# Sample values in two halves, and attention outputs spread over more steps, in a two-layer decoder kernel

## The chip, the cores and the metric

The kernel runs on one core of one Trainium2 chip. The metric is the device time of one execution in microseconds (us), lower is better.

## What is computed

One inference step of a two-layer decoder, in fp32, for a prompt group (16 learned tokens and 512 tokens) and a sample group (8 rows with one new token each and 512 past tokens in a paged cache). Layer 0 has one wide input projection that feeds a pooling mixer and a differential attention of 8 heads; layer 1 is gated linear attention with 4 heads. The change touches layer 0 only. Of it, what matters:

```python
def diff_attn_sample(q, k, v, k_past, v_past, lam):
    ...
    p = jax.nn.softmax(jnp.concatenate([s_past, s_new], axis=-1) * DA_SCALE, axis=-1)
    pd = (p[:, :, 0] - lam * p[:, :, 1]).astype(v.dtype)
    return (jnp.einsum('bhqk,bkhe->bqhe', pd[..., :P], v_past)
            + jnp.einsum('bhqk,bkhe->bqhe', pd[..., P:], v))
...
    o = rms_norm(o, subln_g) * (1.0 - LAMBDA_INIT)
    mix = jnp.concatenate([pool_out * jax.nn.silu(pool_gate),
                           o.reshape(B, T, ATTN_WIDTH) * jax.nn.silu(attn_gate)], axis=-1)
```

The prompt's attention is the same with a causal mask, over 528 queries in five blocks: four of 128 and a tail of 16.

## The kernel before

All activations are held transposed, channels on the 128 partitions and the 536 tokens (528 of the prompt, 8 of the sample group) along the free axis. Every projection is made of **tiles** of 128 output channels, each in two **chunks** (the two halves of the 2048 input channels). One chunk is 48 matmuls on TensorE (PE): fp32 is split into a high and a low part, and each product is made of three. A chunk's weights come by a DMA that SyncE (SP) issues (`wraw`, L426), ScalarE (ACT) rounds them (`whi`, L634), GpSimd (POOL) subtracts (`wlo`, L554), and PE may start. The buffers of `wraw` are two, so SP's load of a chunk waits for POOL's subtraction two chunks earlier.

Layer 0 runs four times through `pair(g)`, g = 0 to 3, one pass for two attention heads (A and B) and two pooling channel groups. Each engine has its own `pair`. A pass has 12 tiles, that is 24 **steps** s = 0 to 23; at each step PE does one chunk and then the small jobs that `PAIR_PLAN[s]` lists, strictly in the order written there:

- `S{t}{h}`: the scores of query block t of head h; DVE (VectorE) takes their maxima (L1420), ACT the exponentials (L726), DVE combines the two softmax maps into `pd` (L1432 to L1435, for the tail block L1439 to L1441 into `probw`).
- `PT{t}{h}`: transposes of these probabilities, evacuated by DVE's `probs_out` (L1448); `O{t}{h}`: the product with the values, evacuated by `output` (L1456). `SS{a}{h}`: sums of squares for the norm of a head, read by ACT in `o_rstd`; `mix_head` applies them on DVE.
- `ST`, `SD`: the sample group's scores and probabilities. The keys of its cache are multiplied on POOL (L575) and summed on DVE (L1469).
- `V0`, `V1`: probabilities times cached values for rows 0 to 3 and 4 to 7 of the sample group, 32 matmuls each. Four buffers `kv` hold the cached values of four rows, so SP fetches rows 4 to 7 (at its step c = 23) only once V0 is done; before that it reads their 16 page numbers, and the fetch is 16 DMAs of 128 KB. The same four buffers hold the keys before.
- `W`: transposes of the gathered result rows `vrow`, which `sample_values` adds to the sample output; then ACT squares it (L782), PE sums it (`SN`), ACT makes the reciprocal root (L785, L787), and `sample_mix` (L1559, L1561) writes the mix.
- `UT` and `PO{j}{a}`: the pooling mixer. `PO` waits for DVE's `window_means` (L1494 to L1504), which makes g + 1 steps of window sums for each of two groups; `pooled_out` (L1554) evacuates it.

All jobs except the scores share two PSUM banks in turn, in the order of the plan: a job waits until the job two places before it has been evacuated. Scores have their own banks.

DVE's order of work per step is written out in its own `pair`: an evacuation of a finished tile, `probs_out`, `output`, maxima and combine of a score block, key sums, and then the single jobs. Every wait in that list holds up all that stands behind it. The same holds for ACT: its split of the next weights, then the exponentials, copies, norms and the `sigmoid` of a gate tile (L685 to L687), which DVE's `gate` (L1396) uses.

Of the kernel before, what the change touches and what calls it, by code (L numbers as in the profile page):

```python
# [19 lines left out]
ALU = mybir.AluOpType  # L20
# [34 lines left out]
class Signal:  # L55
# [27 lines left out]
PAIR_TILES = ["qA", "kA", "qB", "kB", "vA", "gA", "vB", "gB", "u0", "u1", "p0", "p1"]  # L83
PAIR_PLAN = {
# [6 lines left out]
}  # L91

HEAD_LINKS = 14
# [63 lines left out]
def build(nc, A, O, n_both, n_first, n_second):  # L157
# [3 lines left out]
    with ctx:  # L161
# [107 lines left out]
        exp_done = sig("exp_done", ("credit", "a", 1), ("pair", ATTN, PAIRS))  # L269
        pd_ready = sig("pd_ready", ("pair", ATTN, PAIRS))  # L270
        rope_ready = sig("rope_ready", ("pair", ["qA", "kA", "qB", "kB"], PAIRS))
        osq_ready = sig("osq_ready", ("pair", ["A", "B", "s"], PAIRS))
        ro_ready = sig("ro_ready", ("pair", ["A", "B", "s"], PAIRS), ("head", ["o"], GH))
        sigmoid_ready = sig("sigmoid_ready", ("pair", ["gA", "gB", "p0", "p1"], PAIRS), ("head", ["g0", "g1", "g2", "g3"], GH))
        s_qk, s_kout = sem("s_qk"), sem("s_kout")
        s_vout = [sem("s_vout0"), sem("s_vout1")]
# [56 lines left out]
        sall = sb0("sall", [P, NPG, 4 * NB])  # L333
        sprob = sb0("sprob", [4 * NB, 512])
        pds = sb0("pds", [P, 96])
        vrow = sb0("vrow", [P, 4 * P])
# [290 lines left out]
        def _(act):  # L627
# [61 lines left out]
            def pair(g):  # L689
# [56 lines left out]
                for s in range(24):  # L746
                    tile = (s + 2) // 2
                    split(n0 + tile, s % 2, tile % 2)
                    if s == 3:
                        act.wait_ge(*free_d.before("pair", BY_DVE["pair"][0], g))  # L750
                        act.dma_start(spool[:], A["state_pool"][:, :, bass.ds(g * 256, 256)].rearrange("b r c -> (b r) c")).then_inc(s_sg, 16)
                        act.dma_start(pw[:], A["pool_w_0"][bass.ds(g, 1)].rearrange("o (c p) d -> p (o c) d", p=P)).then_inc(s_pw, 16)
                    if s == 5: k_rows(0)
                    if s == 9: k_rows(1)
                    if s == 10: v_rows(0)
                    if s == 12: sigmoid("pair", "gA", n0 + 5, g)
                    if s == 14:
                        v_rows(1)
                        o_square(0)
                    if s == 15: o_rstd(0)  # L760
                    if s == 16: sigmoid("pair", "gB", n0 + 7, g)
                    if 8 <= s < 13: exps(s - 8, 0)
                    if 16 <= s < 21: exps(s - 16, 1)
                    if s == 17:

                        act.wait_ge(*max_ready.at("pair", "s", g))
                        act.activation(sprob[:], sprob[:], ACT.Exp, bias=small2[0:32, 34:35], scale=SCALE, accum_out=small2[0:32, 35:36])
                        act.activation(small2[0:32, 36:37], small2[0:32, 40:41], ACT.Exp, bias=small2[0:32, 34:35], scale=SCALE).then_inc(exp_done.sem, 1)
                    if s == 21:
                        act.wait_ge(*full.at("pair", "UT", g))  # L770
                        act.wait_ge(s_uout, 32 * g + 1)
                        act.copy(utok[0:TB, :], bank_of("pair", "UT")[0:TB, 0:256]).then_inc(s_fa, 1)
                        act.wait_ge(*free_a.at("pair", "UT", g))
                        act.dma_start(pool_prompt[0, :, bass.ds(g * 256, 256)], utok[1:TAIL, :]).then_inc(s_uout, 16)
                        act.dma_start(pool_sample[:, CTX - 1, bass.ds(g * 256, 256)], utok[TAIL:TB, :]).then_inc(s_uout, 16)
                    if s == 22:
                        sigmoid("pair", "p0", n0 + 10, g)
                        o_square(1)
                    if s == 23:
                        o_rstd(1)  # L780
                        act.wait_ge(*free_d.at("pair", "W", g))
                        act.activation(small2[:, 0:16], small[:, 32:48], ACT.Square).then_inc(osq_ready.sem, 1)  # L782
                sigmoid("pair", "p1", n0 + 11, g)
                act.wait_ge(*full.at("pair", "SN", g))
                act.activation(small2[:, 16:32], bank_of("pair", "SN")[:, 0:16], ACT.Ln, scale=1.0 / P, bias=eps).then_inc(s_fa, 1)  # L785
                act.wait_ge(*free_a.at("pair", "SN", g))
                act.activation(small2[:, 16:32], small2[:, 16:32], ACT.Exp, scale=-0.5).then_inc(ro_ready.sem, 1)  # L787

            with act.Fori(0, PAIRS) as g:
                chain.enter(g, PAIR_LINKS_ACT)  # L790
# [190 lines left out]
        def _(pe):  # L981
# [56 lines left out]
            def pair(g):  # L1038
# [15 lines left out]
                def run(op):  # L1054
# [89 lines left out]
                    elif kind == "PO":  # L1144
                        j, a = int(op[2]), int(op[3])
                        pe.wait_ge(s_d, g + 1)
                        pe.wait_ge(s_pw, g * 16 + 16)
                        for k in range(2):
                            last = matmul(out[:, 0:TH], pw[:, k, j * P:(j + 1) * P], ub[:, k, META + a * TH:META + (a + 1) * TH],
                                          start=k == 0, stop=k == 1)  # L1150
                        done(last)
                    elif op[0] == "V":
                        i = int(op[1])
                        if i == 0:
                            pe.wait_ge(*free_d.at("pair", "SD", g))
                        for b in range(KB):
                            pe.wait_ge(s_kv[b], 256 * g + 128 + 64 * (i + 1))
                        for k in range(NPG):
                            for b in range(KB):
                                c = 16 * k + 2 * (KB * i + b)  # L1160
                                last = matmul(out[32 * b:32 * b + 32, 0:2 * P], pds[:, c:c + 32], kv[b][:, k, :],
                                              start=k == 0, stop=k == NPG - 1)
                        done(last)
                    elif op == "W":
                        pe.wait_ge(*free_d.at("pair", "V1", g))
                        for j in range(4):
                            last = transpose(out[:, j * P:(j + 1) * P], vrow[:, j * P:(j + 1) * P])
# [155 lines left out]
        def _(dve):  # L1323
# [65 lines left out]
            def pair(g):  # L1389
# [144 lines left out]

                def value_rows(i):
                    dve.wait_ge(*full.at("pair", f"V{i}", g))
                    dve.tensor_copy(vrow[:, 2 * P * i:2 * P * (i + 1)], bank_of("pair", f"V{i}")[:, 0:2 * P]).then_inc(s_fd, 1)

                def sample_values():

                    dve.wait_ge(*full.at("pair", "W", g))
                    src = bank_of("pair", "W").rearrange("p (i n) -> p i n", i=2)
                    for h in range(2):
                        x = os.rearrange("p (i b h) -> p i b h", i=2, h=2)[:, :, :, h]
                        last = dve.tensor_tensor(x, x, src[:, :, (P + 1) * h:(P + 1) * h + 97:32], ALU.add)
                    last.then_inc(s_fd, 1)

                def pooled_out(j):
# [14 lines left out]
                for s in range(24):  # L1563
# [24 lines left out]
                        evac(n0 + 10 + (s - 21) // 2, (s - 21) // 2, tz[:])  # L1588
                    for hb, s0 in ((0, 8), (1, 16)):
                        t = s - s0  # L1590
                        if 1 <= t <= 3: probs_out(t - 1, hb)
                        if t == 5:
                            probs_out(3, hb)
                            probs_out(4, hb)
                        if 2 <= t <= 4: output(t - 2, hb)
                        if t == 6:
                            output(3, hb)
                            output(4, hb)
                        if t == 3: tail_queries(hb)
                        if 0 <= t <= 4:  # L1600
                            maxima(t, hb)
# [7 lines left out]
                    if s == 16: sample_scores()  # L1609
                    if s == 17: sample_softmax()  # L1610
                    if s == 18: sample_probs()
                    if s == 19: value_rows(0)
                    if s == 21: window_means()
                    if s == 22:
                        value_rows(1)
                        gate("p0", mix[:, 2 * g, :])
                        pooled_out(0)
                    if s == 23:
                        sample_values()
                        mix_head(1)  # L1620
                        gate("p1", mix[:, 2 * g + 1, :])
                        pooled_out(1)
                        sample_mix()


            for g in range(PAIRS):
# [252 lines left out]
```

## Time and profile before

| | us |
|---|---|
| median of 3 runs | 2198.22 |
| lowest and highest | 2195.13, 2209.73 |
| the profiled execution | 2198.22 |
| its span, first to last instruction | 2196.3 |
| PE busy in it | 2028.3 |

The profiled execution is the median one; 1.9 us lie around its span. A pass of `pair` takes 205.7 us in it (the second pass starts at about 243.3 us and the third at 449.5 us from the start of the span), of which 24 chunks at about 6 us are some 146 us. In the timelines each row is one instruction or several merged ones. Matmuls overlap, so a row's end reaches a little into the next. In square brackets stands how long the engine had been idle before the row, and what ended that.

### The profile page before, as it was taken

How to read it: one execution, taken by the hardware profiler on the slowest of the kernel's cores; microseconds unless marked ns; L12 is line 12 of the kernel's file. 1: busy time of each engine (PE TensorE's matmuls, PEld its weight loads, DVE VectorE, ACT ScalarE, POOL GpSimd, SP SyncE). 2: the span in 40 equal slices, each digit the busy share in tenths (PEclk: the TensorE clock that was granted, in tenths of full speed). 3: DMA queues.
4: the chain of work that ended last, by engine and by line, in shares of the span. 5: the costliest groups of instructions: out<-in, count | busy, mean ns of one | idle time of the engine just before them, and what ended most of it. 6: DMA issues, size and time to landing. Idle time of an engine off the chain costs nothing.

```text
span 2196.3 us, 39729 instructions
## 1 busy us (share of the span) xinstructions
PE 2028.3 (92%) x15037; PEld 1874.2 (85%) x15037; DVE 803.1 (37%) x1394; ACT 645.1 (29%) x1158; POOL 816.9 (37%) x369
## 2 busy tenths in 40 slices
PE   4999898989889997999799999998999999969996
PEld 4988798989879886999689779976997799759995
DVE  4255236525542555000640533153225323450004
ACT  5122222222221223212332332243234232432122
POOL 1353226224533444545544113312332132234453
PEclk7999999999999998999899999998999899979997
DMA  6444334434442444332234432443245234442322
GB/s 193 152 141 133 88 112 129 130 87 117 137 120 80 136 130 158 96 95 78 90 90 119 142 116 69 116 144 117 73 130 153 89 90 142 135 147 77 95 76 78
DMA packets 357431, 252.46 MB, mean 115 GB/s; under 512 B 15135, under 2 KB 324784, under 8 KB 356720
## 3 DMA queue, kind: packets, MB, share of 16 engines
q1 hardware_dynamic: 316364, 186.75, 29.9%
q10 hardware_dynamic: 40900, 63.41, 8.7%
q8 instruction: 114, 1.87, 0.4%
q14 instruction: 53, 0.43, 0.1%
HBM read 213.61 MB, written 36.96 MB: 114 GB/s over the span
## 4 chain that ended last, share of the span: by engine, by line
PE 76%; issue 8%; DVE 6%; POOL 4%; DMA 2%; ACT 2%; SPq 1%; ACTq 0%; POOLq 0%; DVEq 0%
PE proj L983 61%; PE scratch L983 9%; PE score L983 4%; DMA qb<-q_sample_rows 2%; POOL wlo L554 2%; PE scratch L986 1%; POOL mix L608 1%; SPq L466 1%; DVE xlo L1344 1%; DVE ek L1730 1%; POOL mix L623 1%; SPq L458 0%; DVE tz L1332 0%; DVE probw L1434 0%; DVE mix L1396 0%
## 5 line engine op out<-in xcount | busy, mean ns | idle before, releaser
L983 PE MATMUL proj<-xhi,wlo 128*128 128x268 f32 x4128 | 1212.7, 294 | 73.7 <-issue 21.9
L983 PE MATMUL proj<-xhi,whi 128*128 128x268 f32 x4128 | 1199.0, 290 | 4.4 <-issue 4.4
L983 PE MATMUL proj<-xlo,whi 128*128 128x268 f32 x4128 | 1200.0, 291 | 0.0
L554 POOL TENSOR_TENSOR wlo<-wraw,whi 128x1024 fp32r<-128x1024 f32 x258 | 624.8, 2431 | 1028.0 <-ACT whi L634 1028.0
L983 PEld LDWEIGHTS proj<-xhi,wlo 128*128 128x128 f32 x4128 | 796.8, 193 | 98.2 <-issue 80.3
L983 PEld LDWEIGHTS proj<-xlo,whi 128*128 128x128 f32 x4128 | 796.3, 193 | 6.4 <-issue 5.4
L983 PEld LDWEIGHTS proj<-xhi,whi 128*128 128x128 f32 x4128 | 793.3, 192 | 0.0
L634 ACT ACTIVATE whi<-wraw 128x1024 fp32r<-128x1024 f32 x258 | 264.5, 1046 | 489.9 <-PE proj L983 338.5
L1332 DVE TENSOR_TENSOR tz<-proj,rstd 128x536 f32<-128x536 f32 x72 | 51.5, 716 | 383.1 <-PE proj L983 382.6
L1640 DVE TENSOR_SCALAR mix<-proj,cols 128x536 f32 x32 | 24.8, 776 | 350.8 <-ACT te L640 177.7
L575 POOL TENSOR_TENSOR kv<-kv,qb 128x1024 f32<-128x1024 f32 x32 | 78.6, 2462 | 101.3 <-DMA qb<-q_sample_rows 51.2
L726 ACT ACTIVATE probw<-score,small 128x128 f32<-128x128 f32 (+3 forms) x64 | 33.2, 524 | 118.2 <-DVE small L1421 118.2
L564 POOL TENSOR_TENSOR acc<-acc,te 128x536 f32<-128x536 f32 x16 | 21.5, 1347 | 101.7 <-ACT te L640 101.7
L983 PE MATMUL score<-sst,qd 128*8 128x512 f32 x128 | 57.6, 593 | 0.0
L640 ACT ACTIVATE tz<-proj 128x536 f32<-128x536 f32 x16 | 9.9, 619 | 158.3 <-PE proj L983 158.3
L640 ACT ACTIVATE te<-proj 128x536 f32<-128x536 f32 x16 | 9.9, 619 | 151.8 <-PE proj L983 151.8
L1765 DVE SCALAR_TENSOR_TENSOR sst<-vb,gk,sst 128x512 f32<-128x512 f32 x64 | 47.5, 801 | 8.4 <-ACT sst L896 7.5
L564 POOL TENSOR_TENSOR acc<-acc,tz 128x536 f32<-128x536 f32 x14 | 18.8, 1344 | 82.5 <-ACT tz L640 82.5
L983 PE MATMUL scratch<-gv,kd 128*128 128x512 f32 (+1 forms) x80 | 46.9, 707 | 2.7 <-ACT og L876 2.7
L1645 DVE TENSOR_TENSOR mix<-mix,rstd 128x536 f32<-128x536 f32 x32 | 43.2, 1379 | 6.6 <-ACT rstd L646 6.6
L983 PEld LDWEIGHTS score<-sst,qd 128*8 128x8 f32 x128 | 10.2, 89 | 39.9 <-issue 36.3
L1406 DVE TENSOR_TENSOR te<-scratch,first 128x268 f32<-128x268 f32 x32 | 13.8, 433 | 82.2 <-PE scratch L983 82.2
(260 smaller groups left out, 1809.5 us busy)
## 6 DMA issues: line engine op xcount, KB each, us to landing
wraw<-in_w_in SPq DMA_DIRECT2D x192, 512.0 KB, 4.0
wraw<-in_w_out SPq DMA_DIRECT2D x64, 512.0 KB, 4.0
kv<-in_cache_k SPq DMA_DIRECT2D x128, 128.0 KB, 2.5
kv<-in_cache_v SPq DMA_DIRECT2D x128, 128.0 KB, 2.5
sst<-in_state_gla ACTq DMA_DIRECT2D x32, 512.0 KB, 5.2
out<-sst ACTq DMA_DIRECT2D x32, 512.0 KB, 3.3
hbuf<-h_residual ACTq DMA_DIRECT2D x2, 4288.0 KB, 14.8
vb<-v_sample_rows ACTq DMA_DIRECT2D x32, 256.0 KB, 5.5
```

What stands on the lines that cost most here:

```text
L466: sp.dma_start(kv[b % KB][:, pg, :], src[pg]).then_inc(s_kv[b % KB], 16)
L554: pool.tensor_tensor(wlo[:, slot, :, 0:width], wraw[:, kc, :, 0:width], whi[:, slot, :, 0:width].bitcast(F32), ALU.subtract).then_inc(s_lo, 1)
L564: pool.tensor_tensor(acc[:], acc[:], sq_of[j], ALU.add).then_inc(s_acc, 1)
L575: pool.tensor_tensor(kv[b % KB][:], kv[b % KB][:], qb[b % KB][:, None, :].to_broadcast([P, NPG, 2 * P]), ALU.mult).then_inc(s_prod, 1)
L608: pool.tensor_tensor(mix[:, k, :], mix[:, k, :], hbuf[:, k, :], ALU.add).then_inc(s_hn, 1)
L634: act.activation(whi[:, 2 * par + kc, :, 0:width], wraw[:, kc, :, 0:width], ACT.Copy).then_inc(s_hi, 1)
L726: last = act.activation(prob[:, m, 0:n], score2[:, m, 0:n], ACT.Exp, bias=small[:, 2 + m:3 + m], scale=SCALE, accum_out=small[:, 4 + m:5 + m])
L983: return pe.matmul(out, lhsT, rhs, start=start, stop=stop, skip_group_check=True)
L1332: dve.tensor_tensor(dst, src, rstd[:], ALU.mult).then_inc(s_evac, 1)
L1640: dve.tensor_scalar(dst, proj[(n0 + par) % 2][:, :, 0:TH], gain, None, ALU.mult).then_inc(s_evac, 1)
L1645: dve.tensor_tensor(mix[:, k, :], mix[:, k, :], rstdf, ALU.mult).then_inc(s_yt, 1)
L1765: last = dve.scalar_tensor_tensor(out=sst[i][:, j, :], in0=vb[i][:], scalar=gk[:, j, TP + b:TP + b + 1], in1=sst[i][:, j, :], op0=ALU.mult ...
```

## The change

It does four things, all within `pair` of layer 0.

1. **PE's plan.** PT3 of both heads moves one step earlier (A: 13 to 12, B: 21 to 20), ahead of O2 and the score block S4; O4 stays one step behind O3 as PT4 is taken alone: PT4 and O3 share a step (13, 21), O4 comes in the next (14, 22). At steps 9 and 10 PT0A and PT1A, O0A go ahead of S1A and S2A.
2. **The sample group's values.** `W` (four transposes at step 23) is split into `W0` (two transposes, step 20) and `W1` (step 22). `V1` moves from step 22 to step 21. `vrow` shrinks to half and is used twice. On DVE `value_rows(1)` moves from step 22 to step 21, ahead of `window_means`; `sample_values` becomes two calls at steps 20 and 22.
3. **The end of the pass.** `SN` goes from the last job of step 23 to its first. ACT squares the sample output at step 22 ahead of head B's, and takes SN's root before head B's; `sample_mix` becomes DVE's first job of step 23 in place of its last. The gate's `sigmoid("p1")` is now ACT's last job.
4. **DVE's evacuations** follow the plan: `probs_out(3)` at t = 4, `probs_out(4)` and `output(3)` at t = 5, `output(4)` at t = 6.

SP's program, and with it every fetch, is as before.

```diff
-    8: "RK0B RK1B S0A", 9: "KT0B KT1B S1A PT0A", 10: "VT0A VT1A S2A PT1A O0A", 11: "PT2A O1A S3A",
-    12: "O2A S4A", 13: "PT3A PT4A", 14: "O3A O4A VT0B VT1B", 15: "SS0A SS1A",
+    8: "RK0B RK1B S0A", 9: "KT0B KT1B PT0A S1A", 10: "VT0A VT1A PT1A O0A S2A", 11: "PT2A O1A S3A",
+    12: "PT3A O2A S4A", 13: "PT4A O3A", 14: "O4A VT0B VT1B", 15: "SS0A SS1A",
     16: "S0B SG ST", 17: "PT0B S1B", 18: "PT1B O0B S2B SD", 19: "PT2B O1B S3B V0",
-    20: "O2B S4B UT", 21: "PT3B PT4B", 22: "O3B O4B V1 PO00 PO01",
-    23: "W SS0B SS1B PO10 PO11 SN",
+    20: "PT3B O2B S4B W0 UT", 21: "PT4B O3B V1", 22: "O4B W1 PO00 PO01",
+    23: "SN SS0B SS1B PO10 PO11",
...
                     if s == 22:
                         sigmoid("pair", "p0", n0 + 10, g)
+                        act.wait_ge(*free_d.at("pair", "W1", g))
+                        act.activation(small2[:, 0:16], small[:, 32:48], ACT.Square).then_inc(osq_ready.sem, 1)
                         o_square(1)
                     if s == 23:
+                        act.wait_ge(*full.at("pair", "SN", g))
+                        act.activation(small2[:, 16:32], bank_of("pair", "SN")[:, 0:16], ACT.Ln, scale=1.0 / P, bias=eps).then_inc(s_fa, 1)
+                        act.wait_ge(*free_a.at("pair", "SN", g))
+                        act.activation(small2[:, 16:32], small2[:, 16:32], ACT.Exp, scale=-0.5).then_inc(ro_ready.sem, 1)
                         o_rstd(1)
-                        act.wait_ge(*free_d.at("pair", "W", g))
-                        act.activation(small2[:, 0:16], small[:, 32:48], ACT.Square).then_inc(osq_ready.sem, 1)
                 sigmoid("pair", "p1", n0 + 11, g)
-                act.wait_ge(*full.at("pair", "SN", g))
...
-                    elif op == "W":
-                        pe.wait_ge(*free_d.at("pair", "V1", g))
-                        for j in range(4):
+                    elif op[0] == "W":
+                        pe.wait_ge(*free_d.at("pair", f"V{op[1]}", g))
+                        for j in range(2):
...
                 def value_rows(i):
                     dve.wait_ge(*full.at("pair", f"V{i}", g))
-                    dve.tensor_copy(vrow[:, 2 * P * i:2 * P * (i + 1)], bank_of("pair", f"V{i}")[:, 0:2 * P]).then_inc(s_fd, 1)
+                    if i:
+                        dve.wait_ge(*full.at("pair", f"W{i - 1}", g))
+                    dve.tensor_copy(vrow[:], bank_of("pair", f"V{i}")[:, 0:2 * P]).then_inc(s_fd, 1)
...
-                        if 1 <= t <= 3: probs_out(t - 1, hb)
-                        if t == 5:
-                            probs_out(3, hb)
-                            probs_out(4, hb)
-                        if 2 <= t <= 4: output(t - 2, hb)
-                        if t == 6:
-                            output(3, hb)
-                            output(4, hb)
+                        if 1 <= t <= 5: probs_out(t - 1, hb)
+                        if 2 <= t <= 6: output(t - 2, hb)
...
-                    if s == 19: value_rows(0)
+                    if s in (19, 21): value_rows((s - 19) // 2)
+                    if s in (20, 22): sample_values((s - 20) // 2)
                     if s == 21: window_means()
                     if s == 22:
-                        value_rows(1)
                         gate("p0", mix[:, 2 * g, :])
                         pooled_out(0)
                     if s == 23:
-                        sample_values()
+                        sample_mix()
                         mix_head(1)
                         gate("p1", mix[:, 2 * g + 1, :])
                         pooled_out(1)
-                        sample_mix()
```

## Rows read from the trace of the kernel before

**Rows 1.** The page: busy time of TensorE and its share of the span.
```profile
PE 2028.3 (92%) x15037; PEld 1874.2 (85%) x15037; DVE 803.1 (37%) x1394; ACT 645.1 (29%) x1158; POOL 816.9 (37%) x369
```

**Rows 2.** Waits of PE, whole span: total us, times, longest.
```profile
PE proj L983 <- issue: 26.2, 12, 3.5
...
PE scratch L983 <- DVE probw L1441: 15.6, 4, 4.0
...
PE scratch L983 <- DVE mix L1554: 11.9, 4, 3.0
...
PE scratch L986 <- DVE sall L1469: 5.6, 4, 2.8
```

**Rows 3.** Timeline of PE, second pass, steps 12 and 13: start us, us, work.
```profile
336.41 0.83 PE L983 MATMUL scratch<-pdT,vtok 128*128 128x128 f32 x6
...
344.37 0.60 PE L986 MATMUL scratch<-both,pd 128*128 128x128 f32 x4
348.92 1.19 PE L983 MATMUL scratch<-first,probw 32*128 32x16 f32 x10 [3.95 <-DVE probw L1441]
```

**Rows 4.** Timeline of DVE, second pass: the same operation for heads A and B.
```profile
338.37 2.76 DVE L1435 SCALAR_TENSOR_TENSOR pd<-probw,small 128x512 f32<-128x512 f32 x1
...
409.67 0.75 DVE L1435 SCALAR_TENSOR_TENSOR pd<-probw,small 128x512 f32<-128x512 f32 x1
```

**Rows 5.** Timeline of SP: the fetch of rows 4 to 7, in each of four passes.
```profile
210.03 8.11 SPq L466 DMA_DIRECT2D kv<-in_cache_v  x16
...
416.91 8.85 SPq L466 DMA_DIRECT2D kv<-in_cache_v  x16
...
621.52 8.85 SPq L466 DMA_DIRECT2D kv<-in_cache_v  x16
...
827.14 10.21 SPq L466 DMA_DIRECT2D kv<-in_cache_v  x16
```

**Rows 6.** The page's DMA issues: count, size, median us from issue to landing.
```profile
kv<-in_cache_v SPq DMA_DIRECT2D x128, 128.0 KB, 2.5
```

**Rows 7.** Timeline of PE, passes 1 to 4: V1 and the jobs around it.
```profile
223.00 1.29 PE L983 MATMUL scratch<-kv,pds 128*32 128x256 f32 x20
...
420.09 1.20 PE L983 MATMUL scratch<-first,probw 32*128 32x16 f32 x10
...
427.23 2.17 PE L983 MATMUL scratch<-pdT,vtok 128*128 128x128 f32 x18
...
634.26 1.94 PE L983 MATMUL scratch<-kv,pds 128*32 128x256 f32 x32 [0.90 <-DMA kv<-in_cache_v]
...
841.39 3.60 PE L983 MATMUL scratch<-kv,pds 128*32 128x256 f32 x32 [2.68 <-DVE oT L1456]
```

**Rows 8.** Busy time by stretch; PEclk (after the last bracket) is the granted clock.
```profile
145.10:151.90 6.80, 6.80 (x33) 6.72 (x33) 4.42 (x8) 1.06 (x1) 2.84 (x2) 0.50 0.62 184
240.66:250.90 10.24, 5.86 (x25) 5.79 (x26) 0.17 (x1) 2.00 (x2) 4.66 (x2) 0.50 0.37 106
```

**Rows 9.** Timeline of DVE, fourth pass: first, second and last operation of window_means.
```profile
830.85 0.69 DVE L1494 TENSOR_TENSOR probw<-ub 128x528 f32<-128x528 f32 x1
...
831.71 0.71 DVE L1494 TENSOR_TENSOR probw<-probw 128x528 f32<-128x528 f32 x1
...
840.67 0.17 DVE L1504 SCALAR_TENSOR_TENSOR ub<-small,ub 128x8 f32<-128x8 f32 x1
```

**Rows 10.** Timeline of POOL: products of keys, and the subtraction near window_means.
```profile
338.00 5.38 POOL L575 TENSOR_TENSOR kv<-kv,qb 128x1024 f32<-128x1024 f32 x2
...
434.82 2.40 POOL L554 TENSOR_TENSOR wlo<-wraw,whi 128x1024 fp32r<-128x1024 f32 x1 [16.22 <-ACT whi L634]
```

**Rows 11.** Timeline of PE, end of the second pass and start of the third.
```profile
439.03 0.60 PE L986 MATMUL scratch<-both,vrow 128*128 128x128 f32 x4
...
445.76 0.60 PE L983 MATMUL scratch<-small,both 128*128 128x16 f32 x2 [2.97 <-DVE mix L1554]
449.53 0.56 PE L983 MATMUL proj<-xhi,wlo 128*128 128x268 f32 x1 [3.17 <-issue]
```

More of the change, by code:

```diff
@@ L271, in build @@
         rope_ready = sig("rope_ready", ("pair", ["qA", "kA", "qB", "kB"], PAIRS))
-        osq_ready = sig("osq_ready", ("pair", ["A", "B", "s"], PAIRS))
-        ro_ready = sig("ro_ready", ("pair", ["A", "B", "s"], PAIRS), ("head", ["o"], GH))
+        osq_ready = sig("osq_ready", ("pair", ["A", "s", "B"], PAIRS))
+        ro_ready = sig("ro_ready", ("pair", ["A", "s", "B"], PAIRS), ("head", ["o"], GH))
         sigmoid_ready = sig("sigmoid_ready", ("pair", ["gA", "gB", "p0", "p1"], PAIRS), ("head", ["g0", "g1", "g2", "g3"], GH))
@@ L335, in build @@
         pds = sb0("pds", [P, 96])
-        vrow = sb0("vrow", [P, 4 * P])
+        vrow = sb0("vrow", [P, 2 * P])
         enew = sb0("enew", [4 * NB, 2 * NB])
@@ L777, in pair @@
                         sigmoid("pair", "p0", n0 + 10, g)
+                        act.wait_ge(*free_d.at("pair", "W1", g))
+                        act.activation(small2[:, 0:16], small[:, 32:48], ACT.Square).then_inc(osq_ready.sem, 1)
                         o_square(1)
                     if s == 23:
+                        act.wait_ge(*full.at("pair", "SN", g))
+                        act.activation(small2[:, 16:32], bank_of("pair", "SN")[:, 0:16], ACT.Ln, scale=1.0 / P, bias=eps).then_inc(s_fa, 1)
+                        act.wait_ge(*free_a.at("pair", "SN", g))
+                        act.activation(small2[:, 16:32], small2[:, 16:32], ACT.Exp, scale=-0.5).then_inc(ro_ready.sem, 1)
                         o_rstd(1)
-                        act.wait_ge(*free_d.at("pair", "W", g))
-                        act.activation(small2[:, 0:16], small[:, 32:48], ACT.Square).then_inc(osq_ready.sem, 1)
                 sigmoid("pair", "p1", n0 + 11, g)
-                act.wait_ge(*full.at("pair", "SN", g))
-                act.activation(small2[:, 16:32], bank_of("pair", "SN")[:, 0:16], ACT.Ln, scale=1.0 / P, bias=eps).then_inc(s_fa, 1)
-                act.wait_ge(*free_a.at("pair", "SN", g))
-                act.activation(small2[:, 16:32], small2[:, 16:32], ACT.Exp, scale=-0.5).then_inc(ro_ready.sem, 1)
             with act.Fori(0, PAIRS) as g:
@@ L1536, in value_rows, with sample_values @@
                     dve.wait_ge(*full.at("pair", f"V{i}", g))
-                    dve.tensor_copy(vrow[:, 2 * P * i:2 * P * (i + 1)], bank_of("pair", f"V{i}")[:, 0:2 * P]).then_inc(s_fd, 1)
-                def sample_values():
-                    dve.wait_ge(*full.at("pair", "W", g))
-                    src = bank_of("pair", "W").rearrange("p (i n) -> p i n", i=2)
+                    if i:
+                        dve.wait_ge(*full.at("pair", f"W{i - 1}", g))
+                    dve.tensor_copy(vrow[:], bank_of("pair", f"V{i}")[:, 0:2 * P]).then_inc(s_fd, 1)
+                def sample_values(i):
+                    dve.wait_ge(*full.at("pair", f"W{i}", g))
                     for h in range(2):
-                        x = os.rearrange("p (i b h) -> p i b h", i=2, h=2)[:, :, :, h]
-                        last = dve.tensor_tensor(x, x, src[:, :, (P + 1) * h:(P + 1) * h + 97:32], ALU.add)
+                        x = os[:, 8 * i + h:8 * i + 8:2]
+                        last = dve.tensor_tensor(x, x, bank_of("pair", f"W{i}")[:, (P + 1) * h:(P + 1) * h + 97:32], ALU.add)
                     last.then_inc(s_fd, 1)
```

## The prediction, made before the changed kernel was run

> **What bounds the kernel.** I read the page first: PE is busy 92% of the span [rows 1], so only what PE does, or waits for, can move the time. Next the waits of PE. Four of them come once per pass and belong to the stretch that is changed [rows 2]: PT4A on the tail probabilities (15.6 us over four passes), SN on its PSUM bank (11.9), ST on the key sums (5.6), and the start of the next pass, which waits for nothing that the profile shows (most of the 26.2 "issue"). Then the timelines of PE, DVE, SP and POOL over one pass, to see for each moved job whether what it waits for is there at its new place. The reader is to look at when the input of a moved job is ready, not at how long the job takes.
>
> **Steps 12 to 16 (PT3A, PT4A, O3A, O4A).** In the second pass chunk 12 ends at 336.4 and PT4A starts at 348.92 after 3.95 us of waiting [rows 3]. The change puts PT3A right behind chunk 12. Its input is the last `pd` of DVE, ready at 338.37 + 2.76 = 341.1 [rows 4], so PT3A waits 4.7 us, and O2A and S4A behind it wait too. Chunk 13 then starts at about 343.7 and ends at 349.8 or later; PT4A's input, ready at 348.9 before, is later by one DVE copy (about 0.7 us, as the 0.75 us of a same-sized operation in [rows 4]), so PT4A no longer waits. A wait of 3.95 becomes one of 4.7: +0.7 us, and perhaps one more stretch at half clock (below). What is late next is ST; it waits for key sums whose SP, DMA and POOL chain is not touched, 5.6 us over four passes, at most 2.8 in one, so 1.4 in the mean [rows 2]. That cover swallows the 0.7 us in most passes. I book +0.5 us in all, for a pass in which the cover is thinner; without the cover it would be 4 x 0.7 = 2.8, with one more half-clock loss of 1.7 per pass about +10. A gain is excluded, as ST's data come no sooner. The swaps at steps 9 and 10 only exchange jobs whose inputs are ready: zero. At step 20, PT3B's `pd` is ready at 409.67 + 0.75 = 410.4 [rows 4], before chunk 20 ends (the row of PT4B at 420.09 [rows 7] less PT3B, a chunk of 5.9 and the jobs of step 20 puts that at 411.6); no wait. PT3B and W0 make step 20 longer by 0.6 + 0.3.
>
> **V1, the term that decides.** V1 needs rows 4 to 7 of the cached values. SP issues their 16 DMAs from 416.91 to 425.8 in the second pass [rows 5], with nothing of it changed: it has read 16 page numbers first and V0 was done long before. From the last issue to landing it takes 2.5 us in the median [rows 6] and 3.9 in the third pass, where V1 did wait for it (621.52 + 8.85 = 630.4, V1 at 634.26 [rows 5, 7]). With 3.0 where it isn't seen, the values are there at 221.1, 428.8, 634.3 and 840.4. Before, V1 started at 223.0, 429.4 (427.23 + 2.17), 634.3 and 841.4 [rows 7]: just after. Its new place is behind PT4B and O3B of step 21: 420.09 + 1.20 + half of the 2.17 for O3 and O4 + 0.3 for W0, so 422.7. There PE waits until 428.8, 6 us; by the same working 5, 6, 8 and 8 to 9 us in the four passes. Behind V1 stand all of PE's later work and, on DVE, `window_means`, since `value_rows(1)` now waits in front of it.
>
> Counted from V1's start, which hardly moves:
> - V1 starts earlier by 1.9, 0.6, 0 and 1.0 us; and in the fourth pass its own slow run falls away (3.60 against 1.94 [rows 7], 1.7 us; what slows it now is in the third item). Sum -5.2. The landings after 2.5 or 3.9 would move this by -1.5 or +2.7.
> - Chunk 22 (427.23 - 421.29 = 5.9, with its share of overlap 6.1), O4B (1.1) and W1 (half of 0.60 [rows 11]) ran before V1 and now run after it: 7.5 us a pass, +30.0.
> - After such a wait PE's clock is at half. After the wait of 3.9 us in the first pass it was 0.50 for 6.8 us with 33 matmuls in it [rows 8]; after one of 2.68 us V1 took 3.60 for 1.94 [rows 7]. At half clock a stretch loses half of itself: 1.7 to 3.4 us. I take 2.5, +10.0 (bounds 0 and 14).
> - PO00 now waits for `window_means`. In the fourth pass this takes 840.84 - 830.85 = 10.0 us, and 0.86 less for each missing step of each group [rows 9]: 4.8, 6.5, 8.3 and 10.0. It starts 0.5 us after V1 (which takes 3.6 at half clock). POOL's subtraction for the next pass, 2.40 us at 434.82 [rows 10], now falls into it. While POOL multiplied keys from 338.00 to 343.4 [rows 10], the same DVE operation took 2.76 instead of 0.75 [rows 4]: +2.0. So it ends at V1 + 3.6 + 0.5 + 6.5 + 2.0 = V1 + 12.6 in the second pass, while PE is at PO00 at V1 + 1.9 + 6.1 + 2.5 + 1.4 = V1 + 11.9. Waits: 0, 0.9, 2.7 and 4.4, +8.0 (bounds 1 without POOL's share and with V1 at full clock, 11 with another half-clock stretch).
>
> On the 2.76: the Trainium skill, page "SBUF — State Buffer", section "Who interferes with whom", has the port pair shared by VectorE and GpSimd as an exclusive lock, taken by a VectorE operation with two SBUF inputs or in a 2-port mode; whoever comes second waits out the other's whole instruction. The trace agrees with 2.76 against 0.75. By that rule the window sums are held up for the rest of one POOL operation, at most 2.4; if they shared the bandwidth instead, it would be about half as much, and the sum 4 us less.
>
> **The end of the pass.** From the last chunk's end PE now runs 439.03 to 446.36, 7.3 us, with W (0.6), SS, PO1, the wait of 2.97 and SN [rows 11]. SN first needs no wait for PO10's evacuation: its square was made at step 22. W is gone from here. New are two short waits for ACT, which must read SN before SS1B and SS0B before PO10 can have their banks; ACT has two small operations more in front (estimate 0.5 us). 7.3 - 0.6 - 2.97 + 0.5 = 4.2; 3.1 less, and the 10.24 us at half clock around the turn of the loop [rows 8] should shrink by some, as there is less idling before it; 0.9 for that (bounds 0 and 2.5). The 3.17 "issue" stays. -4.0 for three passes. Behind the last pass the output projection waits for the mix, and there only the tail of SN, root and `sample_mix` is gone from DVE's end: -1.5, an estimate from SN's 0.60 [rows 11] and four operations on a few columns behind it, each shorter than that. Sum -13.5.
>
> **Sum.** +0.5 - 5.2 + 30.0 + 10.0 + 8.0 - 13.5 = +29.8. The profiled execution took 2198.2 in all, as the median did: 2228.0 us.
>
> **Rivals.**
> - *The values are in time.* Then V1 costs no wait, no half clock and no late windows; only the first and last terms stay: 2198.2 + 0.5 - 13.5 = 2185.2, on the faster side. It decides if the last value lands before 422.7 in the second pass's time. Against it: SP's last issue alone is at 425.8 [rows 5], and nothing ahead of it changes. Chance 0.05.
> - *The wait is there, but the clock and the window sums don't add to it:* PE's clock recovers during the gap or the half-clock stretch only replaces another one, and DVE keeps ahead. 2228.0 - 10.0 - 8.0 = 2210.0. For it: the half-clock stretches differ in length from pass to pass. Against: waits of 3.9 and 2.7 us were already followed by one [rows 7, 8]. Chance 0.19.
> - *Nothing is swallowed before ST:* PT3A's longer wait is followed by a longer half-clock stretch, ST's cover of 1.4 us a pass isn't enough, and V1's landing moves too: +10, 2238. Chance 0.07.
> - *The sum as above,* 2228, its own range 2218 to 2240: chance 0.69.
>
> **How the numbers follow.** The range of 8 in 10 goes from 2207, which takes in the second rival, to 2244. About 1% (22 us) is what a measurement of this kernel can tell from no change. The sum's case ends above 2220.2 in most of its weight (0.60 of 0.69), the third rival wholly, and of the second nothing: slower 0.68. The rest, first and second rival and the sum's lower end, is within 1%: 0.30. Faster by over 1% would need more than all that the end of the pass holds: 0.02.
>
> **What would show it.** In the changed profile: a wait of PE of 5 to 8 us, four times, on the DMA of `in_cache_v` (V1); waits on L1435 of some 4.7 us in place of those on L1441; waits of PO00 on DVE that grow from pass to pass; no wait of SN on L1554; a pass longer by 4 to 9 us. I am wrong if V1 starts right behind O3B, if the end of the pass still has a wait of 3 us, or if passes keep 205.7 us with the V1 wait in place, which would mean that another chain set their length.

## The result, and the profile after

| | before | changed |
|---|---|---|
| median, us | 2201.16 (4 runs, 2195.13 to 2209.73) | 2237.31 (4 runs, 2235.77 to 2240.67) |
| span of the profiled execution | 2196.3 | 2229.1 |

The ratio is 1.0164, with a 95% interval of 1.0125 to 1.0202: slower by 36 us in the medians. The forecast was 29.8 us above before, 2228, with a range of 2207 to 2244. The profiled execution of the changed kernel took 2231.26 and lies below the other four; its span is 32.8 us longer, and the accounts below are made on spans. The forecast was added to 2198.2, the median of the three runs known then.

PE's waits over the whole span, in the view of before's [rows 2] (total us, times, longest):

```profile
PE proj L983 <- issue: 27.1, 12, 4.0
PE scratch L983 <- DMA kv<-in_cache_v: 21.4, 4, 6.2
PE scratch L986 <- DVE pd L1435: 16.6, 4, 4.4
...
PE scratch L983 <- DVE small L1546: 8.2, 3, 4.1
...
PE scratch L986 <- DVE sall L1469: 7.8, 4, 2.4
...
PE scratch L986 <- ACT vtok L712: 2.3, 4, 0.6
PE scratch L986 <- ACT ktok L697: 2.1, 4, 0.5
```

The wait of SN for its bank (L1554, 11.9 us) is gone and the one on L1441 (15.6) has become one on L1435 (16.6), as forecast. New are 21.4 us on the values' DMA in four passes (before: 0.9 us, once) and 8.2 us on L1546, that is `sample_values`. The row names L1546 because it is the last thing DVE did before PE went on. PO00 itself needs the window sums and the evacuation of O4B, and in the second pass both stand right ahead of L1546 on DVE, behind V1's copy. The last two rows are new as well, and the prediction had them at nothing.

The timeline of PE in the second pass from step 21 on, the counterpart of [rows 7] and [rows 11]; behind it V1 and PO0 of the fourth pass:

```profile
427.17 1.20 PE L983 MATMUL scratch<-first,probw 32*128 32x16 f32 x10
428.30 1.16 PE L983 MATMUL scratch<-pdT,vtok 128*128 128x128 f32 x8
435.67 3.64 PE L983 MATMUL scratch<-kv,pds 128*32 128x256 f32 x32 [6.21 <-DMA kv<-in_cache_v]
...
446.33 1.28 PE L983 MATMUL scratch<-pdT,vtok 128*128 128x16 f32 x10
447.54 0.44 PE L986 MATMUL scratch<-both,vrow 128*128 128x128 f32 x2
448.59 2.05 PE L983 MATMUL scratch<-ub,pw 128*128 128x268 f32 x8 [0.62 <-DVE small L1546]
...
456.40 0.29 PE L983 MATMUL scratch<-small,both 128*128 128x16 f32 x2
456.54 1.23 PE L983 MATMUL scratch<-pd,both 128*128 128x264 f32 x4
457.80 2.07 PE L983 MATMUL scratch<-ub,pw 128*128 128x268 f32 x8
463.85 0.56 PE L983 MATMUL proj<-xhi,wlo 128*128 128x268 f32 x1 [3.98 <-issue]
...
865.73 3.64 PE L983 MATMUL scratch<-kv,pds 128*32 128x256 f32 x32 [4.44 <-DMA kv<-in_cache_v]
...
882.16 3.60 PE L983 MATMUL scratch<-ub,pw 128*128 128x268 f32 x8 [4.14 <-DVE small L1546]
```

O3B ends at 429.5 and PE stands until 435.67. Then V1 takes 3.64 us in place of 1.94, since the clock is at half. The chunk behind it runs from 439.3 to 446.3, and only then come O4B, W1 and PO0. Before, the chunk and O4B had run ahead of V1, and PO0 followed it directly. The end of the pass is as compact as was hoped: from 456.40 to 459.87 there is no wait, 3.5 us where before it was 7.3 [rows 11].

SP's fetch in the four passes, the counterpart of [rows 5]:

```profile
211.66 8.10 SPq L466 DMA_DIRECT2D kv<-in_cache_v  x16
...
424.36 8.85 SPq L466 DMA_DIRECT2D kv<-in_cache_v  x16
...
638.72 8.85 SPq L466 DMA_DIRECT2D kv<-in_cache_v  x16
...
854.18 9.03 SPq L466 DMA_DIRECT2D kv<-in_cache_v  x16
```

In the second pass the group ends at 424.36 + 8.85 = 433.2, with its last read's issue, and V1 starts 2.5 us after that.

The clock behind V1's wait, in the view of [rows 8]:

```profile
435.60:439.40 3.80, 3.73 (x33) 1.77 (x33) 0.03 (x1) 0.00 (x0) 0.00 (x0) 0.50 0.32 86
439.40:446.00 6.60, 6.60 (x46) 6.60 (x47) 6.18 (x13) 3.00 (x4) 2.43 (x1) 0.83 0.42 113
```

Half clock for V1, and 0.83 in the mean over the chunk.

The window sums in the second pass, DVE, with POOL's subtraction beside them:

```profile
442.56 0.16 DVE L1503 TENSOR_TENSOR small<-small,ub 128x8 f32<-128x8 f32 x1
442.76 2.25 DVE L1504 SCALAR_TENSOR_TENSOR ub<-small,ub 128x8 f32<-128x8 f32 x1
...
448.10 0.17 DVE L1504 SCALAR_TENSOR_TENSOR ub<-small,ub 128x8 f32<-128x8 f32 x1
```
```profile
442.56 2.43 POOL L554 TENSOR_TENSOR wlo<-wraw,whi 128x1024 fp32r<-128x1024 f32 x1 [16.71 <-ACT whi L634]
```

An operation on eight columns takes 0.17 us when it is alone (448.10) and 2.25 when POOL has begun just ahead of it. That is the hold-up of 2.0 us which the prediction took from [rows 4]; the operation ends with POOL's, at 445.0. By the rule of an exclusive lock in the Trainium skill ("SBUF — State Buffer", section "Who interferes with whom") it would do so, and the trace agrees.

### The profile page after: what moved, and what is told of

Read it like the earlier page. It is cut to its first block, busy times and chain, and to the rows that moved or that the text cites. A ratio compares the mean times of both kernels' runs of the same rounds, so it can differ in the third digit from the quotient of the medians.

```text
span 2229.1 us, 39746 instructions
## 1 busy us (share of the span) xinstructions
PE 2036.3 (91%) x15037; PEld 1873.0 (84%) x15037; DVE 813.0 (36%) x1402; ACT 644.5 (29%) x1158; POOL 816.2 (37%) x369
## 4 chain that ended last, share of the span: by engine, by line
PE 70%; issue 10%; POOL 6%; DVE 5%; SPq 3%; DMA 3%; ACT 2%; POOLq 0%; ACTq 0%; DVEq 0%
PE proj L983 57%; PE scratch L983 9%; PE score L983 3%; POOL wlo L554 3%; DMA qb<-q_sample_rows 2%; SPq L466 1%; SPq L458 1%; PE scratch L986 1%; POOL mix L608 1%; POOL kv L575 1%; DVE probw L1494 1%; DVE xlo L1344 1%; DVE ek L1724 1%; POOL mix L623 1%; DMA kv<-in_cache_v 0%
## 5 line engine op out<-in xcount | busy, mean ns | idle before, releaser
L564 POOL TENSOR_TENSOR acc<-acc,tz 128x536 f32<-128x536 f32 x14 | 18.8, 1344 | 82.5 <-ACT tz L640 82.5
L1469 DVE TENSOR_REDUCE sall<-kv 128x16 f32<-128x1024 f32 x32 | 38.4, 1209 | 19.4 <-POOL kv L575 19.3
```

The lines of the kernel that those rows point to most:

```text
L564: pool.tensor_tensor(acc[:], acc[:], sq_of[j], ALU.add).then_inc(s_acc, 1)
L1469: dve.tensor_reduce(sall[:, :, 4 * b:4 * b + 4], kv[b % KB][:].rearrange("p k (m d) -> p k m d", d=64), AX.X, ALU.add).then_inc(s_kred, 1)
```

## Experiments

All times are compared with the kernel before, run beside each variant on the same chip; its median was 2210.54 in the first group of four, 2203.12 in the second and 2204.72 in the third. So ratios are compared, not medians of different groups. Where an expectation is in us, it counts from about 2200 for the kernel before.

**1. V1 back at step 22.** Everything else of the change stays.

```diff
-    20: "PT3B O2B S4B W0 UT", 21: "PT4B O3B V1", 22: "O4B W1 PO00 PO01",
+    20: "PT3B O2B S4B W0 UT", 21: "PT4B O3B", 22: "O4B V1 W1 PO00 PO01",
...
-                    if s in (19, 21): value_rows((s - 19) // 2)
-                    if s in (20, 22): sample_values((s - 20) // 2)
+                    if s == 19: value_rows(0)
+                    if s == 20: sample_values(0)
                     if s == 21: window_means()
                     if s == 22:
+                        value_rows(1)
+                        sample_values(1)
```

> The changed kernel with V1 alone put back one step (step 22, behind O4B; W1 right behind it; value_rows(1) and sample_values(1) at DVE's step 22, behind window_means). Everything else of the change stays. If V1 ahead of its data is what costs, its wait (21.4 us over four passes), the chunk and O4B run behind it (30), the half clock (7) and the waits for window_means (11) go, the gain at the end of the pass (13) stays: 2190 to 2196 us. If the earlier PT3 and the swaps at steps 9 and 10 are what costs, this stays above 2225.

Measured: 2195.5 us, ratio 0.9945 (0.9915 to 0.9976), span 2186.8. The place of V1 alone turns a loss of 1.6% into a gain of 0.6%. The rival, that the earlier PT3 and the swaps are what costs, falls. PE around V1 in the second pass:

```profile
430.50 1.94 PE L983 MATMUL scratch<-kv,pds 128*32 128x256 f32 x32
432.99 0.44 PE L986 MATMUL scratch<-both,vrow 128*128 128x128 f32 x2 [0.55 <-DVE vrow L1539]
433.26 1.97 PE L983 MATMUL scratch<-ub,pw 128*128 128x268 f32 x8
```

V1 no longer waits and runs at full clock, and PO0 follows 2.8 us after its start; in the changed kernel it was 12.9 (435.67 to 448.59). The price is a wait of W1 for the copy, 3.0 us over four passes. The ratio expected was 0.995 to 0.998 (2190 to 2196 of 2200), just above the one measured.

**2. The page reads ahead of the wait.** V1 stays at step 21, but its values come sooner.

```diff
                 for c in range(skip, 24):
+                    if c == 23:
+                        late = [pages_of(cv, b) for b in VALUE_FETCH[23]]
                     load(12 * g + c // 2, c % 2, w_in0, pair_col(c // 2, g))
...
-                    if c == 23:
-                        late = [pages_of(cv, b) for b in values]
```

> The changed kernel with SP's sixteen page reads for rows 4 to 7 ahead of its wait for the weight buffer at step 23 instead of behind it; V1 stays at step 21, no DMA changes its order. SP stands idle there for 6.7 us and the reads take 9.1, so the fetch should start 7 to 9 us sooner and the values land before PE reaches V1. If lateness of the values is the cause: no wait of PE on in_cache_v, 2188 to 2196 us. If V1's place costs through something else (the bank it takes, DVE's order), the time stays at 2225 or more though the values land earlier.

Measured: 2211.47 us, ratio 1.0009 (0.9984 to 1.0034), span 2209.9. SP and PE, second pass:

```profile
410.56 10.09 SPq L466 DMA_DIRECT2D kv<-in_cache_v  x16
```
```profile
421.98 1.16 PE L983 MATMUL scratch<-pdT,vtok 128*128 128x128 f32 x8
423.07 1.93 PE L983 MATMUL scratch<-kv,pds 128*32 128x256 f32 x32
```

The first half of what was expected is there: no wait on the DMA in any pass, V1 directly behind O3B at full clock. So the lateness of the values, and that through SP's sixteen reads, is the cause of the 21.4 us. The ratio expected, 0.9945 to 0.998 (2188 to 2196 of 2200), was missed by 0.3 to 0.6%, for reasons that the trace names. PO00 still waits for the window sums, now 10.0 us in three passes, and in the third pass PE met a wait that was in no account:

```profile
603.11 1.78 PE L983 MATMUL scratch<-first,sprob 32*128 32x16 f32 x8 [1.56 <-DVE pdT L1448]
```
```profile
857.93 3.91 PE L983 MATMUL scratch<-ub,pw 128*128 128x268 f32 x8 [5.03 <-DVE small L1546]
```

At SD PE waits for a bank that DVE frees behind the sample group's softmax. The second row is the fourth pass: a wait of 5.03 and then PO0 at half clock, 3.91 in place of 2.07. What holds DVE up ahead of SD is POOL again. Here are the last operation of that softmax (L1525) and POOL's subtraction in this run, and then L1525 in the third pass of the changed kernel:

```profile
600.34 2.31 DVE L1525 TENSOR_SCALAR enew<-first,small 32x16 f32<-32x16 f32 x1
```
```profile
600.21 2.42 POOL L554 TENSOR_TENSOR wlo<-wraw,whi 128x1024 fp32r<-128x1024 f32 x1 [7.12 <-ACT whi L634]
```
```profile
614.69 0.22 DVE L1525 TENSOR_SCALAR enew<-first,small 32x16 f32<-32x16 f32 x1
```

In the changed kernel POOL's subtraction began at 615.7, behind L1525, and SD had no wait; here it began 0.13 us ahead of it, and L1525 took 2.31 us in place of 0.22. The granted clock was at half from 583.0 to 589.6, behind the wait of ST (1.90 us), and 0.52 in the mean from 603.0 to 610.0, behind that of SD. From ST to V0 this pass took 32.5 us, the other three 25.5 to 25.8. That, the 10.0 us and PO0's half clock in two passes (3.5 us) make 20 of the 23 us by which this span lies above that of experiment 1. The wait at SD does not belong to this edit: the second trace of the changed kernel (experiment 9) has it too, and the first has not.

**3. The window sums ahead of V1's rows on DVE.** V1 keeps its wait.

```diff
-                    if s in (19, 21): value_rows((s - 19) // 2)
+                    if s == 19: value_rows(0)
...
-                    if s == 21: window_means()
+                    if s == 21:
+                        window_means()
+                        value_rows(1)
```

> The changed kernel with window_means ahead of value_rows(1) in DVE's step 21. PE's wait for V1's values stays (21 us), PE's waits for the pooling mixer (8.2 us on L1546 and 3.3 of half clock behind them) should go: 2226 us. If these waits only stand in for another one, 2235 or more.

Measured: 2222.25 us, ratio 1.0055 (1.0038 to 1.0072), span 2218.9. The waits on L1546 are gone, those on the values' DMA remain (19.9 us); in the fourth pass PO0 has no wait and 2.04 us in place of 3.60:

```profile
860.14 3.64 PE L983 MATMUL scratch<-kv,pds 128*32 128x256 f32 x32 [3.97 <-DMA kv<-in_cache_v]
...
871.47 0.44 PE L986 MATMUL scratch<-both,vrow 128*128 128x128 f32 x2
871.99 2.04 PE L983 MATMUL scratch<-ub,pw 128*128 128x268 f32 x8
```

The span is 10.2 us shorter than that of the changed kernel, near the 11 expected; the ratio fell by more, 0.0109 against the first ratio and 0.0077 against the second one (experiment 9). So the order in which one engine meets two waits was worth a third of the whole loss by the spans (10.2 of 32.8 us) and some 0.6 of it by the ratios (0.0109 of 0.0164, 0.0077 of 0.0132).

**4. Steps 9 and 10 as before.**

```diff
-    8: "RK0B RK1B S0A", 9: "KT0B KT1B PT0A S1A", 10: "VT0A VT1A PT1A O0A S2A", 11: "PT2A O1A S3A",
+    8: "RK0B RK1B S0A", 9: "KT0B KT1B S1A PT0A", 10: "VT0A VT1A S2A PT1A O0A", 11: "PT2A O1A S3A",
```

> The changed kernel with steps 9 and 10 as before (S1A ahead of PT0A, S2A ahead of PT1A and O0A). The changed trace has waits of PE of 0.5 us on ktok L697 and 0.6 on vtok L712 in each pass that the kernel before has not. If they delay the pass, and with it the chain of fetches, by their full size: 4.4 us less, 2233. If the chain of fetches swallows them: 2237.

Measured: 2232.77 us, ratio 1.0099 (1.0070 to 1.0128), span 2230.8. The ratio is below both expectations, the span is not shorter. The two waits of PE on L697 and L712 are gone (4.4 us), but PT3A's wait on L1435 has grown from 16.6 to 18.8 us: half of what the swaps cost is met again one wait further on.

**5. Head A's PT and O jobs as before** (plan of steps 12 to 14, and DVE's `probs_out` and `output` of head A):

```diff
-    12: "PT3A O2A S4A", 13: "PT4A O3A", 14: "O4A VT0B VT1B", 15: "SS0A SS1A",
+    12: "O2A S4A", 13: "PT3A PT4A", 14: "O3A O4A VT0B VT1B", 15: "SS0A SS1A",
```

> The changed kernel with head A's PT3, PT4, O3 and O4 as before (PT3A and PT4A at step 13, O3A and O4A at step 14); head B as changed. The wait on L1435 (16.6 us) should turn back into one of 15.6 on L1441. ST started 110.4 to 111.3 us after the first rotation product of its pass before the change and 112.3 to 113.0 after it; if PT3A's place is the cause, about 1 us of that goes, the swaps at steps 9 and 10 keep the other 0.6 to 1, and the kernel is 4 us below the changed one (ratio to before 1.014 or 1.013). If PT3A's place costs nothing behind ST: ST stays at 112.9 and the ratio at 1.016.

Measured: 2224.78 us, ratio 1.0104 (1.0075 to 1.0133), span 2226.8. The wait on L1435 is one of 13.4 us on L1441 again. The ratio is below the one expected (1.013 or 1.014).

As the spans of 4 and 5 lie within 2.3 us of the changed kernel's 2229.1, while the ratios are 0.006 lower, the changed kernel was timed again:

**9. The changed kernel again.**

> The changed kernel itself, timed again beside the kernel before on the chip and in the hour of the run below. The variants with the swaps undone and with head A's PT jobs undone stood at 1.010, each 0.006 below the changed kernel's 1.0164, though their traces differ from the changed one's by only 1 to 3 us. If the two parts are worth what their ratios say: 1.016 again. If the changed kernel's first ratio was high: 1.011 to 1.013.

Measured: 2235.2 us, ratio 1.0132 (1.0079 to 1.0185), span 2233.5: neither the one nor the other, and the interval takes in both. What one of the two parts is worth alone can't be settled by these ratios. The trace also shows how much one kernel differs from run to run: V1 waits 15.3 us for its values where the first trace had 21.4, since PE comes later in the first two passes, where SD waited:

```profile
193.60 1.05 PE L983 MATMUL scratch<-first,sprob 32*128 32x16 f32 x8 [1.57 <-DVE pdT L1448]
```

What the two parts do together is plainer. In the changed kernel PT0A and PT1A wait for banks that ACT frees:

```profile
319.84 0.33 PE L986 MATMUL scratch<-both,pd 128*128 128x128 f32 x1 [0.53 <-ACT ktok L697]
...
328.29 0.44 PE L986 MATMUL scratch<-both,pd 128*128 128x128 f32 x2 [0.57 <-ACT vtok L712]
```

Before, a score block stood between and covered that; scores have banks of their own. And PT3A waits up to 4.4 us. ST started 111.0 us after the first rotation product of its pass before (mean of four), 112.8 in the changed kernel, 112.1 with the swaps undone, 112.2 with head A's jobs undone, and 110.9 with both (experiment 8). This is steadier than the ratios: the other four traces with the first half as changed have 112.5 to 112.9, and those with all of it as before 110.7 to 111.0. The second pass's ST, before and changed:

```profile
376.93 0.82 PE L986 MATMUL scratch<-both,sall 128*32 128x128 f32 x4 [2.78 <-DVE sall L1469]
```
```profile
384.73 0.61 PE L986 MATMUL scratch<-both,sall 128*32 128x128 f32 x4 [2.06 <-DVE sall L1469]
```

It comes later because the chain that ends in the key sums starts later too. POOL's first product waits for the query rows, and SP fetches these behind a transfer (L496) that waits for what DVE makes at step 10. In the second pass, before and changed:

```profile
327.64 0.38 SPq L496 DMA_DIRECT2D new_key_scores<-small  x1
```
```profile
335.12 0.38 SPq L496 DMA_DIRECT2D new_key_scores<-small  x1
```

That is 62.0 us after the first rotation product of the pass before and 63.3 in the changed kernel.

**6. The end of the pass alone.** The kernel before, with SN first, W in two halves (V1 at step 22, W1 behind it) and the new order of ACT and DVE at steps 22 and 23.

```diff
-    20: "O2B S4B UT", 21: "PT3B PT4B", 22: "O3B O4B V1 PO00 PO01",
-    23: "W SS0B SS1B PO10 PO11 SN",
+    20: "O2B S4B W0 UT", 21: "PT3B PT4B", 22: "O3B O4B V1 W1 PO00 PO01",
+    23: "SN SS0B SS1B PO10 PO11",
```

> The kernel before with the third part of the change alone: SN first in step 23, ACT's and DVE's order of the end, and W as two halves with W0 at step 20 and W1 right behind V1 at step 22 (V1 stays at step 22). If the end of the pass is worth what the traces say: -12.6 us from it, +3 from W1's wait for the copy right behind V1, about 9 to 10 us faster than before, ratio 0.996. If the wait of SN only moves elsewhere: 1.000.

Measured: 2195.2 us, ratio 0.9978 (0.9951 to 1.0005), span 2182.9. The span is 13.4 us shorter, but the ratio gives 5 us, and its interval reaches no change. The interval takes in the gain expected (0.996) and the rival of none (1.000), so it does not decide between them; shown is only that the wait on L1554 is gone (it is in no row of PE's waits).

**7. The page reads alone,** in the kernel before (the diff of experiment 2).

> The kernel before with SP's sixteen page reads ahead of the load of step 23 and nothing else: a control for the earlier page reads. Before, V1 waited for values 0.9 us once; so the values that come sooner should be worth 1 us or less, ratio 0.999 to 1.000. If the page reads bound the kernel before already, through the next pass's first weights, ratio below 0.997.

Measured: 2209.93 us, ratio 1.0031 (1.0005 to 1.0056): a loss, small but outside both expectations. The weights of the next pass now come sooner too, and POOL's subtraction falls into the window sums, which it didn't before. Third pass, DVE, POOL and PE:

```profile
635.52 2.72 DVE L1500 SCALAR_TENSOR_TENSOR ub<-probw,ub 128x512 f32<-128x512 f32 x1
```
```profile
635.31 2.39 POOL L554 TENSOR_TENSOR wlo<-wraw,whi 128x1024 fp32r<-128x1024 f32 x1 [9.78 <-ACT whi L634]
```
```profile
639.27 3.57 PE L983 MATMUL scratch<-kv,pds 128*32 128x256 f32 x32 [2.94 <-DVE oT L1456]
```

The operation takes 2.72 in place of 0.69, the evacuation behind the sums is late, and V1 waits 2.94 us for its bank and runs at half clock; in the fourth pass it waits 4.82 (before: 2.68). A transfer that lands sooner is no gain by itself.

**8. All four together.** The changed kernel with the edits of experiments 2, 3, 4 and 5.

> The changed kernel with four things: page reads early, window_means ahead of value_rows(1), head A's PT and O jobs as before, steps 9 and 10 as before. V1 at step 21 then has its values, PO00 its windows, and ST is as early as before the change: what stays is the gain at the end of the pass (12 to 13 us) and no wait of W1 behind V1. Ratio 0.994, 2198 where before is 2210; below the variant with V1 at step 22 (0.9945) by 5 us or more if the first half's lateness is what that one still pays. If another chain sets the length of a pass by then: 0.995 or more.

Measured: 2191.81 us, ratio 0.9949 (0.9922 to 0.9975), span 2185.4. V1 stays at step 21 and the loss is a gain of the size of experiment 1, but not larger than that. PE has no wait on the values' DMA and none on L1546. What takes their place in the third and fourth passes is a wait of W1, 4.4 us in the two, as V1's copy and the evacuation of O4B now stand behind the window sums on DVE:

```profile
839.96 0.41 PE L986 MATMUL scratch<-both,vrow 128*128 128x128 f32 x2 [2.56 <-DVE oT L1456]
```

The expectation of no wait of W1 behind V1 was wrong in these two passes. The order on DVE moves a wait from one job to another, and here the one left is shorter.

**10. V1 at step 22, with the first half as before** (the edits of experiments 1, 4 and 5).

> The variant with V1 at step 22 (ratio 0.9945), with steps 9 and 10 and head A's PT and O jobs as before the change too. Its ST should start at 110.3 to 111.3 us into the pass instead of 112.0 to 113.3. If this lateness costs PE in full: 6 us less, ratio 0.992. If waits further on swallow it, as V1 is no longer waiting for a fetch: 0.9945 again.

Measured: 2188.52 us, ratio 0.9924 (0.9895 to 0.9952), span 2186.6. It is the fastest median of a variant and beats both kernels; against experiment 1 (0.9945) the intervals overlap, so the 0.002 between them is not shown. ST is at 110.7 us, as expected, but the two spans are alike (2186.8 and 2186.6). Kept from the change are SN first, W in halves, and head B's PT3 one step earlier.

## Why the prediction was right, and where its steps missed

The mechanism and its place came as forecast: PE waits for the cached values at V1, what had run before V1 now runs behind it, and the window sums come late. So did four of the five signs that were to show it, with two of V1's waits (4.8 and 4.4 us) just under the 5 to 8 named. The fifth, passes longer by 4 to 9 us, was exceeded: they grew by 6.6, 9.4, 10.7 and 9.7 us. In the table a pass counts from its first rotation product to that of the next one, the fourth to the first row of the output projection, and the marks in it are the starts of V1 and PO0 on PE.

| term | predicted, us | measured, us |
|---|---|---|
| start of V1 within the pass, with the first half | -3.0 | -1.5 |
| from V1's start to PO0's start | +46.3 | +46.3 |
| from PO0's start to the next pass | -13.5 | -8.4 |
| outside the four passes | 0 | -3.6 |
| sum | +29.8 | +32.8 |

The four passes together grew by 36.4 us, 6.6 more than forecast. The total came within 3 us partly by luck: 3.6 us fell away outside them, where the change does nothing.

The second row is V1's slow run, the chunk, O4B and W1 behind it, the half clock and the wait for the window sums; before, PO0 followed V1 by 1.9 us in three passes and 3.5 in the fourth, in the changed kernel by 11.5, 12.9, 14.5 and 16.4. That it agrees to the tenth is luck too, for its parts don't, or do so by errors that cancel:

- **The half-clock loss** behind V1's wait had been put at 2.5 us a pass, 10 in all. V1 lost 1.7 us in three passes and 1.5 in the third; the chunk behind it lost nearly nothing in the first and third pass and 0.9 to 1.0 in the others. That is 8 to 9 us.
- **The waits for the window sums** had been put at 0, 0.9, 2.7 and 4.4. By the prediction's own working (V1 + 12.6 against V1 + 11.9 in the second pass) they would be 0, 0.7, 2.5 and 4.2, so 7.4 and not 8.0. PE's waits were 0, 0.62, 3.43 and 4.14, so 8.2. But PO0 then ran at half clock in two passes (3.91 and 3.60 for 2.07), 3.4 us that stood only in the upper bound, and that fall into the third row of the table.
- **V1's wait** had been put at 5, 6, 8 and 8 to 9 us and was 4.8, 6.2, 6.0 and 4.4. PE came later than forecast, by the late ST. The fetch began later in the pass as well, but V1 started 2.4 to 2.8 us after its last issue, where 3.0 and in the third pass 3.9 had been taken, and in the fourth pass the issues took 9.03 us where they had taken 10.21 before.
- **"The swaps at steps 9 and 10 only exchange jobs whose inputs are ready: zero"** was wrong. The inputs were ready, the banks were not: 0.53 and 0.57 us in each pass, 4.4 in all.
- **"That cover swallows the 0.7 us in most passes"** was wrong as well, and so was that the chain of the key sums is not touched. ST starts 1.8 us later in a pass and still waits, 7.8 us against 5.6: the chain that it waits for is itself started by DVE's work at step 10 (L496, 1.3 us later in the second pass), so it moved with PE. In the sum it shows little, as V1's wait for its values took up the rest. In experiment 2, where V1 has no wait, this lateness comes into view: V1 starts 156.7 to 157.6 us after the first rotation product in three passes, and in three passes of experiment 8 after 155.1 to 155.6.
- **The end of the pass.** From the end of its last chunk to its last row the second pass takes 3.9 us less, more than the 3.1 forecast. But PO0's half clock takes 3.4 us back, and the 0.9 us a pass hoped for from a shorter stretch at half clock at the turn of the loop did not come: from the last row to the next first rotation product it was +0.6, +2.1 and -1.0 us. Together with the end of the last pass this makes -8.4 in place of -13.5.

Of the rivals, "the values are in time" is excluded by the trace. Its price was wrong as well: in experiment 2 the values are in time, and the span is 2209.9 and not about 2185, as the window sums stay late. "The clock and the window sums don't add to it" is refuted by V1's and PO0's rows at half clock, and for the window sums by experiment 3. "Nothing is swallowed before ST" was true in what it said of ST, but did not cost its 10 us. The chances of slower add up to 0.67 (0.60 and 0.07), where 0.68 was written.

## What to carry to other kernels

Before a job is moved ahead on the bounding engine, ask for each thing that it waits for when that is ready in the trace of before: its input, its output bank and its DMA's last landing. A job that used to start just after its data has no room to move: its start stays where the data put it, and what had run ahead of it now comes behind it, here 30 us of work. The 21 us of wait are largely the same time seen from the other side and are not added to that. On top come the slow clock behind the wait, 8 to 9 us here, and 8 us from another engine whose queue held the same wait. Ask also what starts the chain that is to cover a delay: if the delayed stretch starts it, it covers nothing. If a transfer is to come sooner, look also at what else will start sooner behind it, and at whom that collides with.

## What was not expected of the hardware

A VectorE operation on eight columns was held for 2.25 us by one GpSimd operation; the hold doesn't scale with the size of the held operation: it added 2.1 us to operations of 0.17 (L1504) and 0.22 us (L1525) and 2.0 us to one of 0.69 (L1500). Whether it happens is a matter of tenths of a microsecond in GpSimd's start, so the same kernel has it at SD in one trace and not in the other.

The clock behind a wait is not the same each time either. Waits of PE of 1.56 us (SD, experiment 2) up to 6.2 us were followed by matmuls at half clock, 1.78 us for a job that takes 1.06. But behind waits of 1.57 us (SD, experiment 9) and 2.56 us (W1, experiment 8) the matmuls ran at full clock. Single spans of the same kernel differ by several us, 2229.1 and 2233.5 for the changed one; how much of that is due to these two effects was not worked out.
